# First layer: gate products with 512 columns in two banks

### What is the reference?

```python
mod_x = (jax.nn.silu(c) @ w_ada[l] + b_ada[l])[:, None, :]         # 6 x 1024 columns
sh_a, sc_a, g_a, sh_m, sc_m, g_m = jnp.split(mod_x, N_MOD, axis=-1)
qa, ka, va, qb, kb, vb, ga, gb = jnp.split(h @ w_in, IN_OFFSETS, axis=-1)   # ga, gb: 1024 columns each
ya = _sweep_query_blocks(_gqa_attend, qa, ka_all, va_all)
yb = _sweep_query_blocks(lambda qq, kk, vv: _diff_attend(qq, kk, vv, lam), qb, kb_all, vb_all)
merged = jax.nn.sigmoid(ga) * (ya @ w_oa) + jax.nn.sigmoid(gb) * (yb @ w_ob)
x = x + g_a * (merged @ w_out)
```

### What does the change do?

A gate block is now 512 columns wide, with one bank for each half q, and takes four steps; there are four such blocks. A piece is two slices of 128 input rows by 512 columns, in place of four slices by 256 columns. Blocks 0 and 2 use banks 2 and 3, blocks 1 and 3 banks 0 and 1. A block is evicted by two copies of 512 columns in steps 22, 26, 30 and 34, right behind the exponentials of the step; before, one copy of 512 columns ran in every second step from 20 to 34. The modulation columns of sets 7 and 9 move to bank 0, those of set 10 go from step 29 to step 31, and each set waits for the eviction of the block that its bank held. A gate block waits for the mod_add of the set that stood in its bank, and mod_add for sets 6 to 11 comes first in DVE's step.

```diff
@@ -315,14 +315,21 @@
         a_blocks = {"kva": ("kva", 0, (0, 1)), "qa0": ("qa", 0, (2,)), "qa1": ("qa", 256, (3,)), "kb0": ("kb", 0, (0, 1)),
                     "kb1": ("kb", 256, (2, 3)), "qb0": ("qb", 0, (0,)), "qb1": ("qb", 256, (1,)), "vb0": ("vb", 0, (2, 3)),
                     "vb1": ("vb", 256, (0, 1))}
-        for i, bank in enumerate((3, 0, 1, 0, 1, 0, 1, 0)):
-            a_blocks["gate", i] = ("gagb"[2 * (i // 4):2 * (i // 4) + 2] + str(i % 4 // 2), 256 * (i % 2), (bank,))
+        gate_slabs = ("ga0", "ga1", "gb0", "gb1")
+
+        def gate_bank(i):
+
+            return 0 if i % 2 else 2
+
         a_order = [("kva", 0), ("qa0", 0), ("qa1", 0), ("kva", 1), ("qa0", 1), ("qa1", 1)]
-        a_order += [(n, p) for n in ("kb0", "kb1", "qb0", "qb1", "vb0", "vb1", *(("gate", i) for i in range(8))) for p in range(2)]
+        a_order += [(n, p) for n in ("kb0", "kb1", "qb0", "qb1", "vb0", "vb1") for p in range(2)]
         a_pieces = []
         for name, p in a_order:
             slab_, col, _ = a_blocks[name]
             a_pieces.append((("in", slab_), load_at["in", slab_][1][:, 4 * p:4 * p + 4, col:col + 256]))
+        for n in gate_slabs:
+            for p in range(4):
+                a_pieces.append((("in", n), load_at["in", n][1][:, 2 * p:2 * p + 2, :]))
         for half in range(2):
             for n in ("oa", "ob"):
                 for p in range(2):
@@ -334,11 +341,11 @@
                  ("kb0", 1, 4, None, 8, 10), ("kb1", 0, 4, 3, 10, 12), ("kb1", 1, 4, None, 10, 12), ("qb0", 0, 4, 2, 12, 14),
                  ("qb1", 0, 4, 2, 14, 16)]
         ada_first = {4: 5, 5: 8, 6: 14, 7: 17, 8: 20, 9: 23, 10: 26, 11: 29}
-        ada_column = {4: 9, 5: 12, 6: 17, 7: 20, 8: 23, 9: 26, 10: 29, 11: 32}
+        ada_column = {4: 9, 5: 12, 6: 17, 7: 20, 8: 23, 9: 26, 10: 31, 11: 32}
 
         def ada_columns_at(s):
 
-            return PS[{4: 6, 5: 7}.get(s, 2)][:, 8 * (s - 4):8 * (s - 4) + 8]
+            return PS[{4: 6, 5: 7, 6: 2, 7: 0, 8: 2, 9: 0, 10: 2, 11: 2}[s]][:, 8 * (s - 4):8 * (s - 4) + 8]
 
         def proc_ps(i):
 
@@ -702,7 +709,8 @@
             def ada_features(s):
                 e.wait_ge(*s_scaled.of(s, 7))
                 if s != 5:
-                    e.wait_ge(*({4: s_mod.of(1), 6: s_vev.of("vb0", 0)}[s] if s in (4, 6) else s_mod.of(s - 1)))
+                    e.wait_ge(*{4: s_mod.of(1), 6: s_vev.of("vb0", 0), 7: s_vev.of("vb1", 0), 8: s_vev.of("gate", 0, 0),
+                                9: s_vev.of("gate", 1, 0), 10: s_vev.of("gate", 2, 0), 11: s_mod.of(10)}[s])
                 for j in range(4):
                     i = e.matmul(ada_columns_at(s)[:, 2 * j:2 * j + 2], W(("ada", s))[:, 0, 128 * j:128 * j + 128], C("one", 2),
                                  start=True, stop=True, skip_group_check=True)
@@ -744,9 +752,6 @@
                 if p == 0 and name in ("kb0", "kb1", "qb0", "qb1", "vb0", "vb1"):
                     for x in {"kb0": ("kva",), "kb1": ("qa0", "qa1"), "qb0": ("kb0",), "qb1": (), "vb0": ("kb1",), "vb1": ("qb0", "qb1")}[name]:
                         bank_free(x)
-                if p == 0 and name[0] == "gate":
-                    i = name[1]
-                    e.wait_ge(*s_vev.of(*((("vb0", 1), ("vb1", 0), ("vb1", 1))[i] if i < 3 else ("gate", i - 2))))
                 e.wait_ge(*s_wlo.of(*n))
                 w = a_halves(t)
                 for who, bank in enumerate(banks):
@@ -759,6 +764,19 @@
                             u = [u_of[who][:, r, 4 * p + k, 128 * q:128 * q + 128] for r in range(2)]
                             i = mm3(PS[bank][:, T * q:T * q + T], u, part(w, T, T * k), p == 0 and q == 0 and k == 0, p == 1 and q == 1 and k == 3)
                 i.then_inc(*s_piece.up(*n))
+
+            def gate_block(t):
+                i, p = (t - 18) // 4, (t - 18) % 4
+                if p == 0:
+                    for q in range(2):
+                        e.wait_ge(*s_vev.of(*((("vb0", q), ("vb1", q))[i] if i < 2 else ("gate", i - 2, q))))
+                    e.wait_ge(*s_mod.of((6, 7, 8, 9)[i]))
+                e.wait_ge(*s_wlo.of("a", t))
+                for q in range(2):
+                    for k in range(2):
+                        u = [ux[:, r, 2 * p + k, 128 * q:128 * q + 128] for r in range(2)]
+                        last = mm3(PS[gate_bank(i) + q], u, part(a_halves(t), 512, 512 * k), p == 0 and k == 0, p == 3 and k == 1)
+                last.then_inc(*s_piece.up("a", t))
 
             def heads_turn(i):
 
@@ -825,6 +843,8 @@
             def turn_b(h):
 
                 bank = 3 if h < 2 else 7
+                if h == 0:
+                    e.wait_ge(*s_vev.of("gate", 2, 1))
                 for q in range(2):
                     v = 2 * h + q
                     e.wait_ge(*s_broot.of("diag", v))
@@ -899,8 +919,10 @@
                 return [a.mh[:, r, k, 128 * q:128 * q + 128] for r in range(2)]
 
             for t in range(46):
-                if t < 34:
+                if t < 18:
                     block(t)
+                elif t < 34:
+                    gate_block(t)
                 elif t < 42:
                     merge(t)
                 else:
@@ -945,7 +967,7 @@
                 if t == 36:
                     e.wait_ge(*s_mod.of(5))
                     for h in range(2):
-                        e.wait_ge(*s_vev.of("gate", 6 + h))
+                        e.wait_ge(*s_vev.of("gate", 3, 1 - h))
                         for j in range(4):
                             i = e.matmul(PS[(1, 0)[h]][:, 128 * j:128 * j + 128], M(2, 4 * h + j).to_broadcast([128, 128]), C("ident"),
                                          start=True, stop=True, skip_group_check=True)
@@ -1683,6 +1705,13 @@
                 u = unit_at(t - 1)
                 if u is not None:
                     unit_exp(u)
+                if t in (22, 26, 30, 34):
+                    i = (t - 22) // 4
+                    e.wait_ge(*s_piece.of("a", t - 1))
+                    e.wait_ge(*s_qk.of((3, 7, 13, 15)[i]))
+                    for q in range(2):
+                        copy((a.sga if i < 2 else a.sgb)[:, q, 512 * (i % 2):512 * (i % 2) + 512], PS[gate_bank(i) + q]
+                             ).then_inc(*s_vev.up("gate", i, q))
                 now = [i for i, x in enumerate(procs) if x[4] == t]
                 for i in now:
                     heads_square(i)
@@ -1702,20 +1731,14 @@
                     e.wait_ge(*s_piece.of("a", t - 1))
                     for who in range(2):
                         values(a.vb, n, bank + who, who, 256 * ((t - 16) // 2))
-                if 20 <= t <= 34 and t % 2 == 0:
-                    i = (t - 20) // 2
-                    e.wait_ge(*s_piece.of("a", t - 1))
-                    if i % 2 == 0:
-                        e.wait_ge(*s_qk.of((3, 7, 13, 15)[i // 2]))
-                    copy((a.sga if i < 4 else a.sgb)[:, :, 256 * (i % 4):256 * (i % 4) + 256],
-                         PS[a_blocks["gate", i][2][0]].rearrange("p (q n) -> p q n", q=2)).then_inc(*s_vev.up("gate", i))
                 if t == 33:
                     e.wait_ge(*s_y.of("square", 15))
                     e.activation(a.rrb, a.ssb, ACT.Sqrt, bias=C("eps5", 1), scale=1.0 / 128).then_inc(*s_xr.up("b"))
                     e.preload_act_table(ACT.Sigmoid)
                 if t in (33, 35):
-                    for i in range(4):
-                        e.wait_ge(*s_vev.of("gate", i if t == 33 else 4 + i))
+                    for i in range(2):
+                        for q in range(2):
+                            e.wait_ge(*s_vev.of("gate", i if t == 33 else 2 + i, q))
                     sigmoid(a.sga if t == 33 else a.sgb)
                 if t == 35:
                     e.preload_act_table(ACT.Sin)
@@ -2317,6 +2340,9 @@
                        ALU.subtract).then_inc(*(s_ulo.up("merged", half) if j else s_ulo.up("merged", half, "first")))
 
             for t in range(4, 46):
+                for s in range(6, 12):
+                    if ada_column[s] == t - 1:
+                        mod_add(s, ada_columns_at(s))
                 u = unit_at(t - 1)
                 if u is not None:
                     unit_max(u)
@@ -2343,8 +2369,8 @@
                     merge((t - 38) // 4)
                 if t + 4 < 50:
                     low_a(t + 4)
-                for s, step in ada_column.items():
-                    if step == t - 1:
+                for s in (4, 5):
+                    if ada_column[s] == t - 1:
                         mod_add(s, ada_columns_at(s))
                 for i in now:
                     heads_norm(i)
```

### Where does the old version spend its time?

One profiled execution on the slowest core, in us unless ns is written; L12 is line 12 of the kernel. 1 busy time (PEld: TensorE's weight loads), 2 busy tenths in 40 slices (PEclk: granted clock), 3 DMA queues, 4 the chain that ended last, 5 costly groups with the idle time before them and its releaser, 6 DMA issues.

```text
span 1802.5 us, 22988 instructions
## 1 busy us (share of the span) xinstructions
PE 1747.1 (97%) x9334; PEld 1028.0 (57%) x9334; DVE 823.1 (46%) x1511; ACT 587.6 (33%) x1121; POOL 22.4 (1%) x59
## 2 busy tenths in 40 slices
PE   6999999999999999999999999999999999999999
PEld 4998885333333333333333332348888888888887
DVE  3888964122122211122212121244677776767776
ACT  4446662110111111111011110135554446664443
POOL 1020010000000000000000000000000000000000
PEclk9999999999999999999999999999999999999999
DMA  8666578999999999999999999996336546425550
GB/s 321 234 203 232 198 286 352 430 431 430 430 431 430 431 430 430 430 430 431 431 430 431 430 431 430 431 375 222 124 111 229 191 137 260 141 95 186 187 202 32
DMA packets 122044, 563.08 MB, mean 312 GB/s; under 512 B 7217, under 2 KB 53425, under 8 KB 97361
## 3 DMA queue, kind: packets, MB, share of 16 engines
q1 hardware_dynamic: 121104, 558.70, 76.6%
q10 hardware_dynamic: 832, 2.89, 0.4%
HBM read 560.52 MB, written 1.05 MB: 312 GB/s over the span
## 4 chain that ended last, share of the span: by engine, by line
PE 85%; DMA 11%; DVE 2%; ACT 2%; issue 1%; SPq 0%; DVEq 0%; ACTq 0%
PE ps L1131 19%; PE ps L1158 11%; PE ps L1423 9%; PE ps L679 8%; PE ps L680 8%; PE ps L681 8%; DMA ring<-in_w_up 5%; DMA arena<-in_w_up 5%; PE ps L1424 5%; PE ps L1093 3%; PE ps L1065 3%; PE ps L1006 1%; PE ps L793 1%; PE ps L1086 1%; DMA ring<-in_w_in 1%; DVE part L2140 1%
## 5 line engine op out<-in xcount | busy, mean ns | idle before, releaser
L2140 DVE TENSOR_TENSOR part<-ring,part 128x1024 fp32r<-128x1024 f32 (+2 forms) x300 | 320.9, 1088 | 140.3 <-ACT part L1552 139.6
L679 PE MATMUL ps<-part,part 128*128 128x512 f32 (+1 forms) x888 | 312.0, 351 | 5.4 <-DVE part L2140 3.1
L1552 ACT ACTIVATE part<-ring 128x1024 fp32r<-128x1024 f32 (+2 forms) x299 | 272.5, 945 | 88.8 <-DVE ring L2140 69.6
L680 PE MATMUL ps<-part,part 128*128 128x512 f32 (+1 forms) x888 | 301.4, 339 | 0.0
L681 PE MATMUL ps<-part,part 128*128 128x512 f32 (+1 forms) x888 | 301.0, 339 | 0.0
L1131 PE MATMUL ps<-ring,arena 128*64 128x512 f32 x1216 | 268.6, 595 | 5.4 <-DMA ring<-in_w_up 4.7
L1423 PE MATMUL ps<-part,part 128*128 128x512 f32 x704 | 250.5, 398 | 0.0
L2137 DVE TENSOR_SCALAR arena<-ps 128x512 f32<-128x512 f32 x64 | 44.3, 692 | 413.3 <-PE ps L1131 413.3
L1424 PE MATMUL ps<-part,part 128*128 128x256 f32 x704 | 197.8, 281 | 0.0
L1131 PEld LDWEIGHTS ps<-ring,arena 128*64 128x64 f32 x1216 | 84.7, 137 | 186.1 <-issue 172.6
L679 PEld LDWEIGHTS ps<-part,part 128*128 128x128 f32 x888 | 167.6, 189 | 32.7 <-issue 8.6
(11 more groups left out here) (280 smaller groups left out, 1507.7 us busy)
## 6 DMA issues: line engine op xcount, KB each, us to landing
ring<-in_w_down SPq DMA_DIRECT2D x39, 2048.0 KB, 31.6
ring<-in_w_up SPq DMA_DIRECT2D x38, 2048.0 KB, 32.3
ring<-in_w_gate SPq DMA_DIRECT2D x38, 2048.0 KB, 31.2
arena<-in_w_up SPq DMA_DIRECT2D x26, 2048.0 KB, 32.5
ring<-in_ffn_w_in SPq DMA_DIRECT2D x44, 1024.0 KB, 7.6
arena<-in_w_down SPq DMA_DIRECT2D x18, 2048.0 KB, 31.9
spare<-in_w_gate SPq DMA_DIRECT2D x13, 2048.0 KB, 31.1
arena<-in_w_gate SPq DMA_DIRECT2D x13, 2048.0 KB, 29.5
```

Source lines behind the costliest of these rows:

```text
L679: e.matmul(out, x[0], y[0], start=first, stop=False, skip_group_check=True)
L680: e.matmul(out, x[0], y[1], start=False, stop=False, skip_group_check=True)
L1552: return e.activation(out, src, ACT.Copy)
L2140: return e.tensor_tensor(out, x, y, op)
```

### What were the times without the change?

| | |
|---|---|
| median time of 3 runs | 1804.43 us (1804.14 to 1805.98) |
| time of the profiled execution | 1804.31 us, its span 1802.5 us |
| PE busy | 1747.1 us (97%), 9334 products |
| DVE busy | 823.1 us (46%) |
| ACT busy | 587.6 us (33%) |
| chain that ended last | PE 85%, DMA 11%, DVE 2%, ACT 2% |
| L679, L680, L681 (mm3) | 312.0, 301.4 and 301.0 us busy, x888 each |
| granted clock | 1.0 on the profiled core |

### What happened to the run time?

New time over old: 1.0021, so close to no change.

The changed kernel takes 1808.70 us, the median of 19 executions (1805.34 to 1811.91), against 1804.54 us before (19 executions, one of which took 3589.01 us and does not move the median). The ratio is 1.0021, with a 95% interval of 1.0015 to 1.0027: slower by 0.21%, and by 4.2 us from median to median. The forecast was 1804.1 us.

What follows compares the result with a forecast made beforehand. The prediction took PE to set the time of the sixteen gate steps, with DVE close behind. Its terms, -2.4 + 1.0 + 0.5 + 0.6 = -0.3 us, gave 1804.1 us, range 1801.9 to 1806.2 us.

Steps and rivals of the forecast that it cites:

- it stands some 2.4 us ... I charge 1.0 us: Step with modulation set 9: PE waits some 2.4 us for the first gate copy; 1.0 us charged, DVE being behind there.
- the stand going through whole: Slower case: the 2.4 us PE wait counts fully, doubled copies delay two steps, DVE takes most of the gain; 1807.0 us.
- The saving: Sixteen first-layer gate steps: 12 products of 512 columns replace 24 of 256, 0.15 us less per step, 2.4 us in all.
- 0.6 us off because DVE sets the pace late: Late gate steps: about 0.6 us of the 2.4 us gain is lost because DVE sets their pace.
- The doubled gate copies: Step near 166 us: two gate evictions of 0.59 us each may hold back a turn of probabilities by 0.5 us.
- A shift of the stage passes to the end unchanged: Experts behind the gate stage run on in the same order, so the stage's -0.3 us reaches the end time unchanged.

### Why the time went the other way

The change was forecast to leave the time as it was (1804.1 us, range to 1806.2 us). It took 1808.7 us, 4.2 us over before.

**The main cause.** In step 26 TensorE waits 2.29 us, for the first gate copy to leave the bank into which modulation set 9's columns go. Behind that stand its clock fell to one half in both executions of which there is a trace, for 6.6 us in the first and half as long in the second; 23 of 30 executions have a mean clock of 0.998 or less, and none of 54 of the kernel before. Moving those columns one step later, and nothing else, took the stand away and brought the median down to 1806.6 us; step 36 of the merge then began 0.8 us before where the old kernel has it, in place of 3.3 us after. With 128 instructions added at the start as well, which also made the last expert's wait short again, none of eleven executions had a mean clock under 0.999, and the median was 1805.0 us. The wait put alone into the kernel before, with its blocks of 256 columns, made a stand of 2.18 us, cost 1.4 us at full clock, and 4 of 11 executions had a mean clock of 0.997. The changed kernel took 1805.3 us in the two executions of thirty that kept the full clock all through, about 1.0 us over the 1804.3 us of before. The other 3.4 us of its median are the clock: with the stand filled by ten products that nobody reads, the four groups of products behind it (modulation columns, attending, turning and scores) took 3.49 us in place of 6.61 us. In the first trace (1808.70 us) the whole fall lies behind the stand; in the second (1808.63 us) half of it does, and the other half lies near 42 us, ahead of the change, where the kernel with the stand filled had one too.

**The step that failed.** The forecast counted the stand as standing time alone: "it stands some 2.4 us ... I charge 1.0 us". The stand was sized rightly, 2.29 us, and so was what it costs by itself: with the stand filled and the clock kept, step 36 of the merge began about 1.0 us later than with no stand (238.85 us, less the 1.4 us by which an earlier fall had already delayed that execution, against 236.48 us). The reason given, that part of the stand takes the place of later waits, holds too: these waits are 1.2 us with the stand filled and 2.7 us with no stand. What was left out is a term: what TensorE's clock does behind the stand, 3.1 us in the profiled execution. The page of before has the clock at 90% or more in every slice and a mean of 1.0, and the forecast has no term for a change of it. It even named the stand going through whole as its way to be slower, at 1807.0 us, and still left the clock out. At full clock the changed kernel's 1805.3 us would have been within the forecast's range.

**The saving.** The forecast took 2.4 us for 192 products fewer, and 0.6 us off because DVE sets the pace late. The distances were right: 0.23 us from start to start at 512 columns, and 2.74 us for the twelve products of one step (155.22 to 157.96 us). By step 25 the changed kernel was 0.88 us ahead (scores at 184.38 against 185.26 us), near the 1.05 us of seven steps at 0.15 us. After that nothing was added: without the stand the gain at step 36 of the merge was 0.8 us. The late steps go by the exponentials, which wait for DVE's maxima; with the columns of set 9 moved, PE waits for them four times, 2.7 us in all, between 180 and 212 us, against twice and 1.5 us before. So of the 2.4 us, 1.6 us were lost in place of 0.6 us, and 1.2 us of that show as longer waits.

**The doubled gate copies.** They were charged 0.5 us in the step near 166 us. No wait of PE for them shows there. The chain runs through PE up to step 24 without a gap. That these 0.5 us were not spent made up by luck for half of what the saving lacked.

**The rest of the program.** "A shift of the stage passes to the end unchanged" failed by 1.1 us in the profiled execution. The last expert waits 2.46 us for its weights in place of 1.05 us. TensorE's program is 384 instructions shorter (192 products and as many weight loads), and its code fetches fall elsewhere in time, one of them just ahead of the landing that the last expert waits for. With the columns of set 9 moved and 128 instructions put at the idle start of the program, the wait was 1.19 us again. That the place of the code makes the wait is what this pair of profiles shows (2.27 against 1.19 us); that the fetch itself holds up the data is argued from where the fetches lie in eight profiles. The same 128 instructions in the kernel before moved the fetch past the landing and not onto it, and the wait stayed at 1.10 us, so the long wait was never brought about in that kernel.

**The sum.** -0.8 us for the blocks, +1.0 us for the stand, +3.1 us for the half clock behind it, +1.1 us for the last expert: 4.4 us, the difference of the two profiled spans (1806.9 and 1802.5 us). The half clock's part is the 3.3 us at step 36 of the merge less the first two; the four groups behind the stand give 3.1 us by themselves (6.61 less 3.49 us).

### What stays open

Why a stand brings a fall in one execution and not in the next was not settled. In the eight profiles TensorE stood 2.18 to 2.49 us eleven times: three times in step 26, four times at the last expert, and four times just before 42 us, ahead of the gate steps, where it waits for weights that DVE prepares. A fall followed five of the eleven: two in step 26, one at the last expert, two near 42 us. The stand near 42 us is in the kernel before as well, and there no fall followed it in the profiled execution; in the kernel before with the wait of set 9 added, one did. Timelines of PE and windows, the kernel before first:

```profile
42.06 0.39 PE L679 MATMUL ps<-part,part 128*128 128x256 f32 x1 [2.41 <-DVE part L2140]
42.00:46.00 4.00, 3.94 (x34) 3.94 (x34) 2.37 (x3) 1.13 (x2) 0.00 (x0) 1.00 0.13 17
...
42.08 0.58 PE L679 MATMUL ps<-part,part 128*128 128x256 f32 x1 [2.36 <-DVE part L2142]
42.00:46.00 4.00, 3.92 (x20) 3.92 (x21) 2.39 (x3) 1.15 (x2) 0.00 (x0) 0.58 0.11 15
```

Shorter stands are not safe either. One of 1.79 us near 42 us was followed by a fall (the second trace of the changed kernel), and so was one of 1.30 us (set 9 moved, with 128 instructions more):

```profile
25.93 1.05 PE L705 MATMUL ps<-con,ring 128*128 128x2 f32 x8 [1.30 <-ACT ring L1576]
28.00:30.00 2.00, 2.00 (x11) 2.00 (x11) 0.87 (x3) 1.61 (x3) 0.00 (x0) 0.50 1.05 410
```

Stands of 1.62 to 1.64 us near 63 us, one in each profile, never were. The kernel with the wait alone had executions of 0.997 in 4 of 11, but only one execution of it has a trace, and there the only fall was near 42 us. An early fall is worth about 1.5 us. The kernel before is 1.5 us slower in a third to two fifths of its executions, with a mean clock of 0.999, which fits, though no trace of such an execution was taken. The early fall blurs every median here by up to 1.5 us, which is why the executions at clock 1.000 were set beside each other.

### What carries over to other kernels?

Before giving a bank a second user, look up on the timeline when the copy that frees it really ends: one entry of a table, step 27 in place of 26, decided over the stand. Price a new stand of TensorE with what the clock may cost behind it, not by its length alone; here that was about three times the stand's own cost (3.1 against 1.0 us). And when a change of a few microseconds is to be measured, sort the executions by their mean clock before comparing medians, and count how many of each kernel fell: the falls can be the change's own effect.

### What did the runs show of the hardware?

A stand of 2.29 us, with TensorE busy ahead of it, was followed by half clock for 6.6 us in one execution and for about half as long in another of the same kernel. Falls also followed stands of 1.30, 1.79, 2.27, 2.36 and 2.49 us elsewhere; stands of 1.05 to 1.2 us before the late experts never brought one.

Queue 8 fetches code for the engines in pieces of 0.02 MB all through the experts, while the DMA share is 1.00. The Trainium skill, Runtime: NRT & Kernel Launch, Instruction fetch mechanics, says that a sequencer fetches its code ahead in 16 KiB blocks over a DMA queue of its own, and that the cost of crossing from one block to the next is mostly hidden. The size agrees with the rows. At one spot the traces speak against its being hidden: in the four profiles where a fetch lay just ahead of the last expert's landing, TensorE waited about 1.2 us longer than in the other four.
